# One-core decoder layer: memory keys and values made in the opening, and the delta net's gate rows brought through DRAM

**Trace summary.** How to read it: one execution, slowest core, us unless ns; L and a number is a source line. 1 busy time by engine, 2 the same in 40 slices (tenths; PEclk the granted TensorE clock), 3 DMA queues, 4 the chain that set the end, 5 groups by cost and what they waited for, 6 DMA issues and landing times. The chain is left out here.

```text
span 5560.0 us, 74104 instructions
## 1 busy us (share of the span) xinstructions
PE 4641.3 (83%) x27445; PEld 4159.4 (75%) x27445; DVE 3208.7 (58%) x6548; ACT 1561.0 (28%) x2965; POOL 1726.7 (31%) x999
## 2 busy tenths in 40 slices
PE   4999999978887675867963675999999999999996
PEld 3777777765554674847963564999999999999996
DVE  2444444435555112122139996777877777787787
ACT  1333333312222102111000453333333333333332
POOL 0111111111111222112200444555555555555552
PEclk8999999989998887988976887999999999999998
DMA  1000000001110311320310435888878888888885
GB/s 67 29 28 28 28 28 28 28 28 35 41 41 31 134 68 61 126 89 20 123 58 23 136 108 143 295 294 291 293 280 290 280 292 283 291 293 281 295 297 192
DMA packets 299969, 802.58 MB, mean 144 GB/s; under 512 B 43584, under 2 KB 188992, under 8 KB 245696
## 3 DMA queue, kind: packets, MB, share of 16 engines
q0 software_dynamic: 55296, 402.68, 20.5%
q1 hardware_dynamic: 207552, 350.36, 18.1%
q10 hardware_dynamic: 36864, 46.15, 2.6%
HBM read 709.22 MB, written 89.89 MB: 144 GB/s over the span
## 5 line engine op out<-in xcount | busy, mean ns | idle before, releaser
L126 PE MATMUL psum_banks<-f_dense_hi,exp_u_hi 128*128 128x352 f32 x2048 | 668.1, 326 | 77.9 <-POOL exp_u_lo L2236 54.0
L2245 POOL DMA_INDIRECT residual<-in_peer_rows,pick_index x384 | 509.8, 1328 | 576.4 <-DVE psum_banks L2454 510.0
L2442 DVE CUSTOM_DVE_ANT_0 residual<-residual,f_rows 128x1024 f32<-128x1024 f32 x384 | 660.9, 1721 | 40.4 <-DMA residual<-in_peer_rows,pick_index 39.5
L126 PE MATMUL psum_banks<-exp_hidden_hi,exp_v_hi 128*128 128x352 f32 x2048 | 660.6, 323 | 8.2 <-issue 6.8
L127 PE MATMUL psum_banks<-f_dense_lo,exp_u_hi 128*128 128x352 f32 x2048 | 664.2, 324 | 0.0
L128 PE MATMUL psum_banks<-f_dense_hi,exp_u_lo 128*128 128x352 f32 x2048 | 663.9, 324 | 0.0
L127 PE MATMUL psum_banks<-exp_hidden_lo,exp_v_hi 128*128 128x352 f32 x2048 | 659.4, 322 | 0.0
L128 PE MATMUL psum_banks<-exp_hidden_hi,exp_v_lo 128*128 128x352 f32 x2048 | 659.4, 322 | 0.0
L480 PE MATMUL psum_banks<-x_normed,dn_weights 128*128 128x384 f32 (+1 forms) x1536 | 526.3, 486 | 13.8 <-DMA dn_conv_w<-in_dn_conv_w 13.8
L2454 DVE SCALAR_TENSOR_TENSOR psum_banks<-residual,exp_coefs,psum_banks 128x1024 f32<-128x1024 f32 x381 | 487.6, 1280 | 0.0
L126 PEld LDWEIGHTS psum_banks<-f_dense_hi,exp_u_hi 128*128 128x128 f32 x2048 | 389.2, 190 | 87.4 <-issue 32.7
(11 more groups left out here) (480 smaller groups left out, 8981.4 us busy)
## 6 DMA issues: line engine op xcount, KB each, us to landing
exp_stage<-in_peer_u SPq DMA_DIRECT2D x128, 512.0 KB, 4.9
exp_stage<-in_peer_v SPq DMA_DIRECT2D x128, 512.0 KB, 3.8
exp_gates<-expert_gates ACTq DMA_DIRECT2D x256, 176.0 KB, 4.5
expert_gates<-route_gates SPq DMA_DIRECT2D x5, 8192.0 KB, 31.5
dn_weights<-in_w_dn SPq DMA_DIRECT2D x8, 2048.0 KB, 7.3
retrieval_q<-w_pq_stage SPq DMA_DIRECT2D x16, 576.0 KB, 2.8
residual<-retrieval_q SPq DMA_DIRECT2D x9, 1024.0 KB, 6.2
heads<-mixed_heads SPq DMA_DIRECT2D x16, 544.0 KB, 9.3
```

Source lines behind the costliest of these rows:

```text
L126: nc.tensor.matmul(out, w[0], x[0], start=start, stop=False)
L2245: nc.gpsimd.indirect_dma_start(slot[:, n % SLOTS, :, :].rearrange("p x n -> p (x n)"), None, d["peer_rows"], bass.IndirectOffsetOnAxis(ap= ...
L2442: nc.vector.tensor_tensor_reduce(u, u, xg[:, g, :], 1.0, 0.0, ALU.mult, ALU.add, dots[:, r:r + 1]).then_inc(dotted.sem, 1)
```

**Timings so far.**

| what | before |
|---|---|
| runs | 5543.38 us median of 3 (5538.36 to 5554.91) |
| profiled execution | 5561.77 us, span 5560.0 us |
| mean granted TensorE clock in it | 0.914 of full speed |
| PE busy | 4641.3 us, 83% |
| DVE, ACT, POOL busy | 58%, 28%, 31% |

**Task.**

```python
proj = rmsnorm(x, g_mix) @ w_in             # delta net's q, k, v, gate z; state space's x, B, C, z; 32 small columns
beta = sigmoid(beta_raw)
g = -exp(dn_A_log) * softplus(alpha_raw + dn_dt_bias)
# per head and chunk of tokens
gc = cumsum(g)
decay = where(incl, exp(gc[:, None] - gc[None, :]), 0)
lower = where(strict, (k*beta) @ k.T * decay, 0)      # then solve (I + lower), chain over the chunks
attn = q @ k.T * decay
o = rmsnorm(o, dn_norm_w) * silu(z)
...
mk, mv = split(rmsnorm(mem_prompt, g_mem) @ w_mkv)    # 256 memory tokens; both are outputs too
x = x + memory_cross_attention(rmsnorm(x, g_xattn), mk, mv, ...)
x = x + peer_ffn(rmsnorm(x, g_ffn), ...)              # retrieval, 16384 experts
```

**Modification.** Three things are edited.

**Opening.** `opening` takes the place of the loading block, of the first `rmsnorm`, of `gates` and of `memory_kv`. It is one block: x's tiles are squared as each lands; the memory's norm is worked between the steps of x's; the keys are eight groups of eight fp32 matmuls of 128x256 (`mem_keys`), placed between the steps of the gates' chain, and the values (`mem_values`, again 32 matmuls of 128x512) follow them at the end. Weights of keys and values stream through four buffers each. Keys and values are stored twice, as outputs and as DRAM tensors `kept`. Rows 1 (summed log decays) and 4 (beta) of the gate table are turned by four PE transposes and stored in DRAM as `gate_rows`. `linear` for w_xq reads the kept keys and values back behind its first weights.

**Delta net's rows.** `rows(0)` and `rows(4)` are gone from PE. For each head two DMAs of 576 KB bring the log decays into `erow` and beta into `LT`, the same 9 rows of 512 bytes to each of 128 partitions. They are issued for head h+1 when the sample states of head h are ready, ahead of the load of `sample_in`. DVE's differences read `erow` in SBUF, and ACT's exponential over it comes after the one over `decay`, one instruction in place of three. The product with beta reads `LT`, one instruction in place of three.

**Delta net's gate.** `project(3, 2)` moves from before the spread to behind the two groups of transposes, into bank 7; ACT's SiLU of it moves behind the copies of v and k; DVE waits for it before the last product of the turn.

The core of the diff (the gates' own steps, the norm's steps and the copies on ACT are as they were but for names):

```diff
+            @block.sync        # opening
+                early = ("ident", "ones", "gains")
...
+                for k in range(KT):
+                    sp_.dma_start(x[:, k, :], d["xT"][k]).then_inc(x_loaded[k].sem, 16)
+                sp_.dma_start(mn[:, :, :], d["memT"]).then_inc(mem_loaded.sem, 16)
+                sp_.dma_start(ws[:, :, :], d["w_small"]).then_inc(small_loaded.sem, 16)
...
+                for j in range(KT):
+                    if j >= STREAM:
+                        sp_.wait_ge(k_product.sem, k_product.at(j - STREAM + 1))
+                    sp_.dma_start(wk[:, j % STREAM, :, :], d["w_mk"][j]).then_inc(wk_loaded[j % STREAM].sem, 16)
...
+                sp_.wait_ge(v_taken.sem, v_taken.at(2 * MT))
+                for to in kept[1]:
+                    sp_.dma_start(to, v_out[:, :, :]).then_inc(mem_stored.sem, 16)
+            @block.tensor
+                def mem_keys(j):
+                    pe.wait_ge(wk_loaded[j % STREAM].sem, wk_loaded[j % STREAM].at(j // STREAM + 1))
...
+                    for k in range(KT):
+                        mm = nc.tensor.matmul(bank[6 + j % 2][:, 0:MEM], wk[:, j % STREAM, k, :], mn[:, k, :], start=(k == 0), stop=(k == KT - 1))
...
+                # x summed; memory summed; x spread; memory spread
+                pe.wait_ge(mnormed.sem, mnormed.at(KT))
+                for j in range(3):
+                    mem_keys(j)
+                pe.wait_ge(normed.sem, normed.at(KT))
...             # 24 matmuls with w_small
+                mem_keys(3)
...             # nine transposes
+                for j in range(4, 6):
+                    mem_keys(j)
                 pe.wait_ge(vec.sem, vector_at["decays"])
...             # 18 matmuls with tri and total
+                for j in range(6, KT):
+                    mem_keys(j)
...
+                for i, (q, a, b) in enumerate(row_parts):
+                    mm = nc.tensor.transpose(bank[3][0:G * (b - a), P * i:P * i + P], tab[:, q, a:b, :].rearrange("p c g -> p (c g)"), ident[:, :])
+                for k in range(KT):
+                    mem_values(k)
...
-        PROJECTED = (A, A, B, A)
+        PROJECTED = (A, A, B, (*A[0:2], STATES[0]))
...
+                def load_rows(h):
+                    sp.dma_start(per_row(erow), decay_rows[bass.ds(h, 1)].to_broadcast([P, NC, P])).then_inc(rows_loaded.sem, 16)
+                    sp.dma_start(per_row(LT), beta_rows[bass.ds(h, 1)].to_broadcast([P, NC, P])).then_inc(rows_loaded.sem, 16)
...
                     if not last:
+                        load_rows(h + 1)
                         sp.wait_ge(o_ready.sem, o_ready.at(3, h))
                         load_sample(h + 1)
...
                     pe.wait_ge(o_normed.sem, o_normed.at(1, h - 1))
-                    project(2, 0)
-                    pe.wait_ge(cur_ready.sem, cur_ready.at(1, h))
+                    for c in range(3):
+                        project(2, c)
                     pe.wait_ge(evacuated.sem, evacuated.at(6, h))
-                    rows(0, A, const["tri"])
-                    project(2, 1)
-                    project(2, 2)
-                    pe.wait_ge(diff_ready.sem, diff_ready.at(1, h))
-                    pe.wait_ge(erow_ready.sem, erow_ready.at(1, h))
                     project(3, 0)
-                    pe.wait_ge(evacuated.sem, evacuated.at(9, h))
-                    rows(4, B, None)
...
                     project(3, 1)
-                    project(3, 2)
...
                         mm.then_inc(turned.sem, 1)
+                    project(3, 2)
                     pe.wait_ge(v_turned_used.sem, v_turned_used.at(1, h))
...
-                    v.wait_ge(erow_ready.sem, erow_ready.at(1, h))
+                    v.wait_ge(rows_loaded.sem, rows_loaded.at(2, h))
...
-                    for t in range(3):
-                        op = nc.vector.tensor_tensor(c3(Ds, t), c3(Ds, t), B[t][:, 0:384], ALU.mult)
-                    op.then_inc(rowb_used.sem, 1)
+                    then(nc.vector.tensor_tensor(Ds[:, :], Ds[:, :], LT[:, :], ALU.mult))
...
-            memory_kv(nc, bank, const, d, out, mkT, mv)
...
-                linear(nc, bank, "w_xq", cn, d["w_xq"], KT, KT, T, "store", qx)
+                linear(nc, bank, "w_xq", cn, d["w_xq"], KT, KT, T, "store", qx,
+                       prefetch=[(mkT[:, :, :], kept_k, mem_loaded), (mv[:, :, :], kept_v, mem_loaded)])
```

More of the change, by code:

```diff
@@ L251, in gates @@
         bias, rate = sb("bias", [P, G]), sb("rate", [P, G])
         heads = sb("heads", [32, TP])
[L253 to L259, removed]
+        consts_loaded, small_loaded = signal("consts_loaded", 1, 16), signal("small_loaded", 1, 16)
@@ new lines, in opening @@
+        tab_turned, rows_taken, rows_stored = signal("table_turned"), signal("rows_taken"), signal("rows_stored", 1, 16)
+        product, heads_ready, projected, cumulated = (signal(n) for n in ("product", "heads_ready", "projected", "cumulated"))
+        vec, sca = Steps(nc, ctx, "open_vector_steps"), Steps(nc, ctx, "open_scalar_steps")
+        vector_at, scalar_at = {"neg": 4, "u": 5, "decays": 14, "sums": 15, "left": 16, "whole": 17}, {"sigmoid": 1, "exp": 3, "ln": 4, "decayed": 6}
+        V_BANKS = [bank[4 + n] for n in range(4)]
@@ new lines, in mem_values @@
+                def mem_values(k):
+                    pe.wait_ge(wv_loaded[k % STREAM].sem, wv_loaded[k % STREAM].at(k // STREAM + 1))
+                    if k == 0:
+                        pe.wait_ge(k_taken.sem, k_taken.at(KT))
+                    for m in range(MT):
+                        for half in range(2):
+                            mm = nc.tensor.matmul(V_BANKS[2 * m + half][:, :], mn[:, k, P * m:P * m + P], wv[:, k % STREAM, 512 * half:512 * half + 512],
+                                                  start=(k == 0), stop=(k == KT - 1))
+                    mm.then_inc((v_product if k == KT - 1 else v_step).sem, 1)
@@ new lines, in _ @@
+                mm.then_inc(msummed.sem, 1)
+                pe.wait_ge(rstd_ready.sem, 1)
+                for t in range(NC):
+                    mm = nc.tensor.matmul(bank[1 + t // 3][:, P * (t % 3):P * (t % 3) + P],
+                                          rstd[:, t:t + 1].to_broadcast([P, P]), ident[:, :], start=True, stop=True)
+                mm.then_inc(spread.sem, 1)
+                pe.wait_ge(mrstd_ready.sem, 1)
+                for t in range(MT):
+                    mm = nc.tensor.matmul(bank[4][:, P * t:P * t + P], mrstd[:, t:t + 1].to_broadcast([P, P]), ident[:, :], start=True, stop=True)
@@ L300, in _ @@
                 nc.scalar.activation(z[:, :, :], u[:, :, :], ACT.Ln).then_inc(sca.step(), 1)
+                for j in range(4, 6):
+                    take_key(j)
                 act.wait_ge(vec.sem, vector_at["sums"])
@@ L316, in then @@
                     v.wait_ge(vec.sem, vec.now())
+                nc.vector.memset(const["eps"][:, :], EPS)
+                nc.vector.memset(xn[:, :, T:TP], 0.0).then_inc(padded.sem, 1)
+                for k in range(1, KT):
+                    v.wait_ge(squared.sem, squared.at(k + 1))
+                    if k > 1:
+                        v.wait_ge(added.sem, added.at(k - 1))
+                    nc.vector.tensor_tensor(sq[:, 0, 0:T], sq[:, 0, 0:T], sq[:, k, 0:T], ALU.add).then_inc(added.sem, 1)
@@ new lines, in _ @@
+                v.wait_ge(spread.sem, 1)
+                for k in range(KT):
+                    for c, (a, n) in enumerate(CHUNKS):
+                        op = nc.vector.scalar_tensor_tensor(xn[:, k, a:a + n], x[:, k, a:a + n], gain[:, k:k + 1],
+                                                            bank[1 + c][:, 0:n], ALU.mult, ALU.mult)
+                    op.then_inc(normed.sem, 1)
+                v.wait_ge(sca.sem, scalar_at["sigmoid"])
+                v.wait_ge(small_loaded.sem, small_loaded.at(len(names)))
```

224 lines of the change are left out of this document (139 added, 85 removed).

**Forecast.** Chains across engines were taken to bound the opening and memory stage, PE's own list the delta net. Terms -100.7 - 77.4 + 35.0 = -143.1 took the median from 5543.4 to 5400.3 us, range 5382 to 5438.

**Outcome.**

| | before | after |
|---|---|---|
| median of the runs | 5543.9 us (4 runs, 5538.4 to 5554.9) | 5404.4 us (4 runs, 5393.6 to 5411.0) |
| profiled execution | 5561.8 us | 5399.9 us |
| mean granted clock in it | 0.914 | 0.922 |

What follows compares the result with a forecast made beforehand.

Steps and rivals of the forecast that it cites:

- Memory stage: Separate memory stage goes, with the read back of keys and values costed at 0: -100.7 us, bounds -94 and -102.
- Opening: Opening grows by the memory's products, walked step by step to an end at 127.5 us: +35.0, bounds +28 and +50.
- Rival 2: Opening gives no cover for keys and values and grows by 65 us: total -113, 5430 us; chance 0.15.
- Gate rows, 4.02 a turn: Delta net: two broadcast groups of 2.01 us each leave PE per turn; the replacing DMAs' landing is hidden.
- Rival 3: Delta net's row loads land late through a single DMA engine, 38 us late in seven turns: +266, 5666 us; chance 0.03.
- Gate projection, 5.65 a turn: Delta net: the moved projection fills the gap before the first level, which runs at full clock; 11.96 us becomes 6.31.
- Rival 1: Delta net's turn gives only what PE's list loses, 4.0 us, -32 in all: total -97.8, 5446 us; chance 0.13.
- the loss behind the sums: Delta net projections behind the sums of squares: 9.46 us of work took 12.1; the 2.6 us were left in.
- the turn's bounds: Delta net's gain per turn: 7.4 us (-59 in all) to 11 us (-88 in all).
- -77.4: Delta net's whole gain in us: 4.02 + 5.65 = 9.67 a turn, times 8.
- From profile to median: Whole kernel: the sum taken against the profiled 5561.8 us is moved unchanged to the median of 5543.4.
- The clock at the first level: Delta net inverse's first level: the filled gap brings back 1.7 us, 3.70 at clock 0.54 becoming 2.0 at full clock.

Runs made afterwards that it cites:

- experiment 1: The changed kernel run again, unedited, beside the same runs of the kernel before as three other trials: 5407.6 us, ratio 0.9730 to the kernel before.
- experiment 4: The changed kernel with the memory's norm, keys and values taken out of the opening and put back in their own stage: 5479.6 us, ratio 0.9848.
- Experiment 3: The changed kernel with the gate row broadcasts back on PE, the gate's projection left in its new place: 5447.8 us, ratio 0.9794.
- experiment 9: The changed kernel with each partition's row loads reading nine rows of its own from the delta net's weights: 5413.5 us in one execution.
- Experiment 2: The changed kernel with the gate's projection and its SiLU back ahead of the spread: 5475.9 us, ratio 0.9848.
- experiment 6: The kernel before with three more 128x384 matmuls, results unused, in each delta net turn: 5581.8 us over ten runs, ratio 1.0040.
- experiment 7: The changed kernel with the sums of squares in two halves and a projection between them: 5405.8 us, ratio 0.9718.

**Why the prediction was right, and where it was off.**

- **Memory stage.** -100.7 was said, -100.3 found, over the longer stretch of the table. The read back of keys and values behind the first weights of the attention's queries cost nothing to be seen.
- **Opening.** +35.0 was said, +34.9 found in the first profile, and +38.7 in experiment 1's, so the tenth is luck and the walk is not. Its terms add up to 127.7 and not to the 127.5 given. Most steps came out one by one: sums of x at 18.51 (18.4), first key group at 36.00 (36.0), decays at 76.57 (77.0), warm chunk sums 4.27 (4.1), values 27.70 (27.7). The two key groups behind the sums took 8.43 and not 6.9, and the copies, stores and end 127.41 - 117.70 = 9.7 and not 11.0; the two nearly cancel. In experiment 1's profile the chunk sums took 83.26 - 77.11 = 6.15 and the key groups behind them 9.86, at a clock of 0.50 from 80 to 85 us: most of the 3.8 us that this opening is longer is the clock. Rival 2, an opening longer by 65, is refuted by experiment 4: the memory's products cost 45 to 49, and the rest of the new opening gives 10 back.
- **Gate rows, 4.02 a turn.** Experiment 3 gives 4.4 in the mean. Rival 3, late rows, did not occur. But the landing was mis-sized: 4 to 5 us for both together was estimated and 16.6 was measured. I had taken the pace of a plain load; it nearly holds for rows that differ (5.0 and 6.5 in experiment 9), not for the same rows sent to every partition. The time between issue and use covered it: 28.4 us by the old rows, 430.86 - 403.04 = 27.8 now.
- **Gate projection, 5.65 a turn.** The mechanism is as said: no gap, the level at full clock, 5.64 off at that place. Experiment 2 gives 6.8 in the mean. Rival 1, only 4.0 a turn, is out by both experiments.
- **The term that was mis-sized is the clock's share of a turn.** I had left the loss behind the sums as it was, and named only 7.4 to 11 as the turn's bounds; 11.8 came, above them. Means over eight turns say where the 2.2 above 9.67 came from: the sums' own group went from 4.84 to 4.18 us (0.7; in the turns shown its clock was 0.82 before and 1.00 after), the projections behind it from 12.05 - 4.30 = 7.75 to 7.22 (0.5), the last product of the states from 3.15 to 1.88 (1.3). Together 2.5; the 0.3 that are lost again are less than the slow stretch of the one turn of 128.5 (experiment 6), 4.9 us once or 0.6 a turn. In eight turns that is the 18 us between -77.4 and -95.5; in experiment 1's profile the delta net gave -88.7, so 7 of the 18 did not come again. That these are effects of where the clock falls, and not of other work, is shown by experiments 1, 6 and 7, in which turns with one and the same list of PE have different lengths.
- **From profile to median.** I carried the difference over unchanged. The profile of before was 18 above its median, that of after 4.5 below, 22 together; it took back the 18 of the mis-sized term. That 5400 and 5404 lie so close is in part this. By the medians of experiment 1 the gain is 156.
- **The clock at the first level.** The filled gap brought back the first level's 1.7 us: the row at 345.63 takes 2.01 us where the kernel before took 3.73. The Trainium skill ("TensorE: Matmul & The Clock Gate", Part 1) has the clock follow how busy PE has been, and this row agrees. The slow stretch behind the sums doesn't agree if busy is read as in these rows: PE was busy 4.00 of 4.00 us ahead of it (317.70 to 321.70).

**Open.** Why the last product of the states and what follows it are slow in some turns, and which turn is hit, is not settled: the runs show that it changes with the turn's length and with when the delta net starts, and that PE idles 1.67 us ahead of it at either clock. Nor is it settled why the kernel before took 5544 us in one comparison and 5562 in the others. The part from the attention's queries to the end, the same in all kernels but for the read back, took 3237.6 to 3264.5 us in the eleven profiled executions, so a single execution of the whole kernel tells no effect below some 20 us; the stages' own lengths do.

**What to carry to other kernels.**

Independent products from a later stage can go where an earlier one is a chain across engines: here 100 us of a stage became 45 to 49 in the opening. Before moving work within a loop, look for the idle stretch that also lowers the clock: one projection put there gave back the gap and the level's second half, more than its own length. In a loop with a fixed period, cost the clock from a range over all places where it falls, not from one turn, because a few us more or less move it elsewhere, and judge such an edit by the stage's length over several turns and in more than one execution: the changed kernel's delta net took 1039.1 us in one and 1045.9 in another.

**What the runs showed of the hardware.**

- A broadcast of 9 rows of 512 bytes from DRAM to 128 partitions, 576 KB, landed in 11.3 us, and a second behind it in 16.4. Pieces of the same size and number from rows that differ took 5.0 and 6.5.
- A group of one-column fp32 matmuls of 4.06 us kept PE busy all the time at clock 1.00, and the work behind it ran at 0.76. Two groups of 1.97 us with a projection between them were followed by full clock.
- Three matmuls more in a turn made turns of 143.2, 136.6 and 136.6 us, again and again, from turns of 136.6: where the clock falls repeats over several turns of one list. A stretch of 12 us in which PE was busy throughout was at 0.57 in one turn and at 1.00 in the next.
- One kernel in two executions, its loop starting 3.84 us later in the second, had its long turn of 128.5 us first in the one and fourth in the other.
